# Dummy matmuls in TensorE's planned gaps, and two accumulator banks in rotation in place of three

## The chip, the cores and the metric

The chip is one Trainium2 (trn2). The program is written for one core: it is launched on all eight cores of the chip, each with its own slice of the batch and a copy of the weights, and no core talks to another. The metric is the device time of the slowest core in microseconds. The engines are TensorE (PE in the profile, its weight loads PEld), VectorE (DVE), ScalarE (ACT), GpSimd (POOL) and the DMA queues of SyncE (SP) and GpSimd.

## The reference

One layer of a hybrid streaming encoder. Each core handles one new stream of 4096 frames and two running streams of 64 frames, with model width 1024.

```
mod = silu(c) @ w_ada + b_ada                      # six vectors: shift, scale, gate, twice
hn = rms(x) * (1 + sc1) + sh1
q, f, iv, og, xr, gr = split(hn @ w_in)            # six slices of 512 columns
# group 1: 4 heads of 128, gated recurrence in chunks of 64 frames
fgate = lb + (1 - lb) * sigmoid(f)
S, o = chunkwise(S, silu(q), log(fgate), 1 - fgate, iv)
o_hg = rms_per_head(o) * hg_gain * silu(og)
# group 2: width-4 causal convolution, two gates, a linear scan, a gelu branch
xc = conv4(xr);  r, ig = sigmoid(blockdiag(xc));  h = scan(a(r), u(r, ig, xc))
o_rg = h * gelu(gr)
x = x + g1 * (concat(o_hg, o_rg) @ w_out)
hn2 = rms(x) * (1 + sc2) + sh2
x = x + g2 * (relu(hn2 @ w_up) ** 2 @ w_down)      # 1024 -> 4096 -> 1024
y = rms(x) * final_gain
```

## The kernel before, in words

The frames are cut into 17 groups: 16 of 256 frames and a last one of 128 (the two running streams). **Stage 1** (`phase1`) runs the norm, the input projection, both recurrent groups and the output projection for one group after another, and writes the result to a scratch tensor in memory. **Stage 2** (`phase2`) then reads it back group by group and runs the MLP, whose weights take the place of stage 1's weights and buffers (arenas A and B). Stage 2's weights can therefore only be loaded once stage 1 is done with each part.

The order of the work on each engine isn't the order of the code. `Sched` collects every operation with a cost written by hand (`mm` 0.00052 us a column, `act`, `ecost`) and its dependences, then `schedule` replays the list with these costs and gives each engine the operation that is ready first. On ScalarE it looks at six candidates and charges 2.0 us for a change of activation table. `emit` then writes each engine's list in that fixed order, with semaphore waits. An engine thus executes strictly in the planned order, whether or not the plan's clock is right. Two kinds of dependence matter here: data, and the reuse of a buffer or a PSUM bank, which must be read out before it is written again.

PSUM has eight banks. `bankA` gives out banks 0, 1 and 2 in rotation, `bankV` banks 3 and 4, bank 5 holds the recurrence's output, bank 6 scores and state updates, bank 7 transposes. In program order one group of stage 1 draws from `bankA` sixteen times: f (2), q (2), xr (2), gates (4), gr (2), og (2) and the per-head norm of o (2, the matmuls with `ones_bf`). f, q, xr, gr and og are made by `proj_pair`: 16 matmuls of 256 columns fill one bank, which ScalarE, and for q and og VectorE too, then read out. Stage 2 draws sixteen times a group, for the 16 pairs of the up projection; each is read out by one Relu on ScalarE and squared by GpSimd.

Names for a steady group: **norm** is two squares on ScalarE (L540, `xn<-xt`), a sum and a power on GpSimd (`stat`), a scaling on VectorE (`xn`, L550), 16 transposes (L530) and eight read-outs by ScalarE into `hnT`. **rgln** is the logarithm and exponential over `RB`, 1024 columns wide. **LF** is the logarithm that reads the per-head norm's bank. Logarithm and tanh need different activation tables. **conv** is 16 VectorE operations over `XB`/`RA`; a GpSimd cast hands its result to the gates' matmuls. Almost every matmul carries line L527, since one helper records them, every activation L538 or L540, and VectorE's fused operation L555.

Of the kernel before, what the change touches and what calls it, by code (L numbers as in the profile page):

```python
# [47 lines left out]
class Sched:  # L48

    def __init__(self, nc):  # L50
        self.nc = nc
        self.ops = {e: [] for e in ENGS}
        self.all_ops = []
        self.dma_tot = {}
        self.dma_last = {}
        self.dma_sems = {}
        self.stage = ""

    def _collect(self, op, reads, writes, after=()):
        eng = op.eng  # L60
# [72 lines left out]
    def schedule(self):  # L133
        import heapq
        ops = self.all_ops
        for o in ops:
            o.succ = []
            o.fin = None
            o.start = None
        for o in ops:  # L140
            preds = set(t[1] for t in o.deps) | set(o.order_deps)
            o.npred = len(preds)
            for p in preds:
                p.succ.append(o)
        ready = {e: [] for e in ENGS}

        def data_ready(o):
            dr = 0.0
            for t in o.deps:
                p = t[1]  # L150
                f = p.fin + SEM_LAT
                if f > dr:
                    dr = f
            for p in o.order_deps:
                if p.start > dr:
                    dr = p.start
            return dr

        for o in ops:
            if o.npred == 0:  # L160
                o.dr = 0.0
                heapq.heappush(ready[o.eng], (0.0, o.idx, o))
        free = {e: 0.0 for e in ENGS}
        dma_free = [0.0]
        DMA_BW = 230e3
        cur_set = [None]
        new_order = {e: [] for e in ENGS}
        n_done = 0
        total = len(ops)
        while n_done < total:  # L170
            best = None
            for e in ENGS:
                h = ready[e]
                if not h:
                    continue
                if e == "act":
                    cands = heapq.nsmallest(6, h)
                    bc = None
                    for (dr, idx, o) in cands:
                        est = max(free[e], dr)  # L180
                        if o.tset is not None and cur_set[0] is not None and o.tset != cur_set[0]:
                            est += TSWITCH
                        if bc is None or (est, idx) < (bc[0], bc[1]):
                            bc = (est, idx, o)
                    cand = bc
                else:
                    dr, idx, o = h[0]
                    cand = (max(free[e], dr), idx, o)
                if best is None or (cand[0], cand[1]) < (best[0], best[1]):
                    best = cand  # L190
            est, idx, o = best
            e = o.eng
            h = ready[e]
            if h[0][2] is o:
                heapq.heappop(h)
            else:
                h.remove((o.dr, o.idx, o))
                heapq.heapify(h)
            if e == "act" and o.tset is not None:
                cur_set[0] = o.tset  # L200
            o.start = est
            o.bind = None
            if new_order[e] and abs((new_order[e][-1].start + new_order[e][-1].cost) - est) < 1e-9:
                o.bind = ("eng", new_order[e][-1])
            else:
                for t in o.deps:
                    if abs(t[1].fin + SEM_LAT - est) < 1e-9:
                        o.bind = ("dep", t[1])
                        break
            free[e] = est + o.cost  # L210
            if o.dsem is not None:
                xs_ = max(est + o.cost + 0.8, dma_free[0])
                dma_free[0] = xs_ + o.nbytes / DMA_BW
                o.fin = dma_free[0] + 1.2
            else:
                o.fin = est + o.cost
            new_order[e].append(o)
            n_done += 1
            for sc in o.succ:
                sc.npred -= 1  # L220
                if sc.npred == 0:
                    sc.dr = data_ready(sc)
                    heapq.heappush(ready[sc.eng], (sc.dr, sc.idx, sc))
        self.ops = new_order
        self.est_time = max(o.fin for o in ops)
        self.est_busy = {e: sum(o.cost for o in new_order[e]) for e in ENGS}
# [91 lines left out]
def build_nc(n_prompt_groups=NPG, with_sample=True):  # L318
    nc = bass.Bass("TRN2", target_bir_lowering=False)
    S = Sched(nc)  # L320
# [39 lines left out]
    with ExitStack() as st:  # L360
# [128 lines left out]
        PB = [pst("pb%d" % i, [128, 512], F32) for i in range(7)]  # L489
        PB7 = pst("pb7", [128, 1024], BF16)  # L490
        r_PB = [Res("PB%d" % i) for i in range(8)]
        A_BANKS = (0, 1, 2)
        V_BANKS = (3, 4)
        BANKCFG = _os.environ.get("K_BANKS", "base")
        O_BANKS = (5,)
# [7 lines left out]
        def nxt(k, n):  # L503
            v = rot[k]
            rot[k] = (v + 1) % n
            return v

        def bankA():
            return A_BANKS[nxt("A", 3)]

        def bankV():
            return V_BANKS[nxt("V", 2)]
# [661 lines left out]
        for gi in range(NGRP):  # L1174
            phase2(gi)

        S.schedule()
        build_nc.last_sched = S
        S.emit(st, final_tokens=final_tokens)
# [71 lines left out]
```

How the kernel before makes its waits and increments, by code:

```python
        def run_engine(e, engobj, extra_final=None):  # L253
            waited = {}
            for o in self.ops[e]:
                need = {}
                for t in o.deps:
                    key, val = tokkey(t)
                    if val > need.get(key, 0):
                        need[key] = val
                for key, val in need.items():
                    if waited.get(key, 0) >= val:
                        continue
                    waited[key] = val
                    s = esem[key[1]] if key[0] == "e" else self.dma_sems[key[1]]
                    engobj.wait_ge(s, val)
                inst = o.fn(engobj)
                if o.dsem is not None:
                    inst.then_inc(self.dma_sems[o.dsem], 16)
                elif o.signal:
                    inst.then_inc(esem[e], 1)
            if extra_final:
                need = {}
                for t in extra_final:
                    key, val = tokkey(t)
                    if val > need.get(key, 0):
                        need[key] = val
                for key, val in need.items():
                    s = esem[key[1]] if key[0] == "e" else self.dma_sems[key[1]]
                    engobj.wait_ge(s, val)
```

## Time and profile before

| | us |
|---|---|
| two timed runs | 2399.38, 2412.19 |
| median | 2405.78 |
| the profiled execution, own time | 2408.83 |
| its span (slowest core, core 2) | 2406.8 |
| spans of the eight cores | 2389.1 to 2406.8 |
| mean granted TensorE clock | 0.852 to 0.858 |

A span runs from a core's first to its last instruction; the execution's own time is 2.0 us longer. All rows are those of core 2. "Busy" time of TensorE counts matmuls that are pipelined, so neighbours overlap: the spacing of their starts is what one costs. The clock is given as a share of 2.4 GHz, and it is granted at one of two levels, 1.0 (2.4 GHz) or 0.5 (1.2 GHz).

### The profile page before, as it was taken

What the parts mean: (1) busy time and instruction counts of PE and PEld (TensorE: products, weight loads), DVE (VectorE), ACT (ScalarE), POOL (GpSimd) and SP (SyncE); (2) the same over time, 40 slices, a digit from 0 to 9 for tenths busy, and PEclk for the clock granted to TensorE, in tenths of its full rate; (3) what the DMA queues carried; (4) which work ended last, traced back from release to release, by engine and by line L of the source; (5) the groups of instructions that cost most, each with busy time, mean ns of one, the idle gap of its engine ahead of it and who ended that gap; (6) DMA issues with size and microseconds to landing.
All of it is one profiled execution on the core that took longest, in us unless ns stands there. A gap on an engine that the chain in (4) does not pass through costs nothing.

```text
span 2406.8 us, 35921 instructions; the slowest of 8 cores (2389.1 to 2406.8 us)
## 1 busy us (share of the span) xinstructions
PE 1830.7 (76%) x11968; PEld 1134.4 (47%) x11968; DVE 824.7 (34%) x1408; ACT 971.4 (40%) x1776; POOL 956.4 (40%) x1448
## 2 busy tenths in 40 slices
PE   0365767767676767777662679999999999999997
PEld 0233444444344444444341446666666666666664
DVE  1233455666665555666653001111111111111111
ACT  0343565555555665555653212222222222222232
POOL 3233344444433344444422323444444344434434
PEclk9767777887777777887865789999999999999999
DMA  9946010000100101010003961101000001010000
GB/s 176 143 50 108 1 36 36 36 36 36 36 17 19 36 36 36 36 36 36 19 14 83 157 110 36 36 36 36 36 36 36 36 36 36 36 36 36 36 27 27
DMA packets 70484, 113.41 MB, mean 47 GB/s; under 512 B 5152, under 2 KB 48672, under 8 KB 70304
## 3 DMA queue, kind: packets, MB, share of 16 engines
q0 software_dynamic: 46912, 37.88, 11.8%
q1 hardware_dynamic: 23392, 73.24, 8.6%
q8 instruction: 99, 1.62, 0.3%
q14 instruction: 81, 0.66, 0.1%
HBM read 113.58 MB, written 35.41 MB: 62 GB/s over the span
## 4 chain that ended last, share of the span: by engine, by line
PE 53%; DMA 14%; issue 10%; ACT 9%; DVE 7%; POOL 7%; ACTq 0%; DVEq 0%; POOLq 0%; SPq 0%
PE ps_pb L527 51%; ACT sb_arenaB L538 5%; DMA sb_arenaB<-w_ada 3%; DVE sb_arenaB L555 3%; DMA sb_xt<-x_scratch 3%; POOL sb_arenaB L552 3%; DMA sb_arenaA<-w_down 3%; ACT sb_hnT L538 3%; DMA y<-sb_xt 2%; DMA sb_arenaB<-w_up 2%; PE ps_pb L530 2%; POOL sb_arenaB L562 2%; DVE sb_arenaB L562 2%; POOL sb_xt L562 1%; DMA sb_arenaA<-w_in 1%
## 5 line engine op out<-in xcount | busy, mean ns | idle before, releaser
L527 PE MATMUL ps_pb<-sb_arenaA,sb_arenaB 128*128 128x512 bf16 x2640 | 812.4, 386 | 81.6 <-DVE sb_arenaB L555 41.8
L538 ACT ACTIVATE sb_arenaB<-ps_pb 128x512 bf16<-128x512 f32 (+4 forms) x666 | 362.8, 569 | 684.2 <-PE ps_pb L527 582.5
L527 PE MATMUL ps_pb<-sb_hnT,sb_arenaA 128*128 128x256 bf16 (+1 forms) x2720 | 501.8, 323 | 85.4 <-ACT sb_hnT L538 48.1
L527 PE MATMUL ps_pb<-sb_arenaB 128*128 128x256 bf16 (+2 forms) x2576 | 459.1, 270 | 90.8 <-DVE sb_arenaB L555 60.6
L562 POOL TENSOR_TENSOR sb_arenaB<-sb_arenaB 128x512 bf16<-128x512 bf16 (+2 forms) x304 | 329.2, 1103 | 453.1 <-ACT sb_arenaB L538 242.2
L527 PE MATMUL ps_pb<-sb_hnT,sb_arenaB 128*128 128x256 bf16 (+1 forms) x2304 | 371.2, 275 | 61.2 <-DMA sb_arenaB<-w_up 34.2
L527 PEld LDWEIGHTS ps_pb<-sb_hnT,sb_arenaA 128*128 128x128 bf16 x2720 | 291.4, 115 | 212.9 <-issue 131.4
L527 PEld LDWEIGHTS ps_pb<-sb_arenaB 128*128 128x128 bf16 (+1 forms) x2576 | 247.2, 100 | 267.7 <-issue 155.5
L527 PEld LDWEIGHTS ps_pb<-sb_arenaA,sb_arenaB 128*128 128x128 bf16 x2640 | 253.7, 99 | 238.7 <-issue 132.4
L527 PEld LDWEIGHTS ps_pb<-sb_hnT,sb_arenaB 128*128 128x128 bf16 x2304 | 221.5, 101 | 184.4 <-issue 73.9
L562 POOL TENSOR_TENSOR sb_xt<-sb_xt,sb_arenaB 128x512 f32<-128x512 f32 x132 | 182.0, 1379 | 304.0 <-DVE sb_arenaB L562 292.4
L552 POOL TENSOR_SCALAR sb_arenaB<-sb_arenaB,sb_sm 128x128 bf16<-128x128 f32 (+1 forms) x528 | 241.5, 477 | 30.1 <-ACT sb_sm L538 14.0
L562 DVE TENSOR_TENSOR sb_arenaB<-ps_pb,sb_g2bc 128x512 f32<-128x512 f32 x66 | 44.1, 689 | 547.0 <-PE ps_pb L527 546.8
L555 DVE SCALAR_TENSOR_TENSOR sb_arenaB<-sb_arenaB 128x256 f32<-128x256 f32 (+4 forms) x148 | 110.9, 753 | 247.7 <-ACT sb_arenaB L538 247.5
L538 ACT ACTIVATE sb_hnT<-ps_pb,sb_modFM 128x256 bf16<-128x256 bf16 (+1 forms) x224 | 121.6, 543 | 123.4 <-DVE sb_modFM L552 41.1
L550 DVE TENSOR_SCALAR sb_xn<-sb_xt,sb_stat 128x1024 bf16<-128x1024 f32 x66 | 58.5, 887 | 297.2 <-POOL sb_stat L562 218.9
L530 PE MATMUL ps_pb<-sb_ident,sb_xn 128*128 128x128 bf16 x528 | 99.6, 263 | 76.5 <-DVE sb_xn L550 65.2
L565 POOL COPY sb_hc<-sb_arenaB 128x1 f32<-128x1 f32 x72 | 31.3, 435 | 308.4 <-DVE sb_arenaB L571 302.4
L555 DVE SCALAR_TENSOR_TENSOR sb_arenaB<-ps_pb,sb_sm,sb_arenaB 128x128 f32<-128x128 f32 x264 | 92.3, 350 | 104.6 <-PE ps_pb L527 66.9
L527 PE MATMUL ps_pb<-sb_arenaA,sb_hnT 128*128 128x512 bf16 x264 | 103.6, 480 | 28.1 <-DVE sb_arenaB L562 27.8
L540 ACT ACTIVATE sb_xn<-sb_xt 128x1024 bf16<-128x1024 f32 x66 | 69.4, 1052 | 128.6 <-DMA sb_xt<-x_scratch 120.1
L540 ACT ACTIVATE sb_arenaB<-sb_xt 128x1024 bf16<-128x1024 f32 x33 | 34.9, 1056 | 211.2 <-POOL sb_xt L562 211.2
(82 smaller groups left out, 1509.7 us busy)
## 6 DMA issues: line engine op xcount, KB each, us to landing
sb_xt<-xs SPq DMA_DIRECT2D x16, 1024.0 KB, 6.0
x_scratch<-sb_xt SPq DMA_DIRECT2D x16, 1024.0 KB, 4.2
sb_xt<-x_scratch SPq DMA_DIRECT2D x16, 1024.0 KB, 5.1
y<-sb_xt SPq DMA_DIRECT2D x16, 1024.0 KB, 4.4
sb_arenaB<-w_ada POOLq DMA_DIRECT2D x24, 512.0 KB, 10.3
sb_arenaB<-w_up POOLq DMA_DIRECT2D x8, 1024.0 KB, 37.7
sb_arenaA<-w_down POOLq DMA_DIRECT2D x8, 1024.0 KB, 29.2
sb_arenaA<-w_in POOLq DMA_DIRECT2D x6, 1024.0 KB, 29.3
```

What stands on the lines that cost most here:

```text
L527: S.op("pe", lambda e: e.matmul(out, lhsT=lhsT, rhs=rhs, start=start, stop=stop), reads, writes, cost=c)
L530: S.op("pe", lambda e: e.transpose(out, in_, ident[:]), list(reads) + [r_const], writes, cost=0.08)
L538: S.op("act", lambda e: e.activation(out=out, in_=in_, func=func, bias=bias, scale=scale), reads, writes, cost=c, tset=ts_, after=after)
L540: S.op("act", lambda e: e.activation(out=out, in_=in_, func=func, bias=bias, scale=scale, accum_out=accum), reads, writes, cost=c + 0.1, t ...
L550: S.op(eng, lambda e: e.tensor_scalar(out=out, in0=in0, scalar1=s1, scalar2=None, op0=op0), reads, writes, cost=c)
L552: S.op(eng, lambda e: e.tensor_scalar(out=out, in0=in0, scalar1=s1, scalar2=s2, op0=op0, op1=op1), reads, writes, cost=c)
L555: S.op("dve", lambda e: e.scalar_tensor_tensor(out=out, in0=in0, scalar=scalar, in1=in1, op0=op0, op1=op1), reads, writes, cost=ecost("dve ...
L562: S.op(eng, lambda e: e.tensor_tensor(out=out, in0=in0, in1=in1, op=op), reads, writes, cost=c)
L565: S.op(eng, lambda e: e.tensor_copy(out=out, in_=in_), reads, writes, cost=ecost(eng, nel(out), "ts"))
```

## The change

Two things change. After the schedule is made, a pass walks over TensorE's list. Wherever the plan's own clock (not the chip's) shows TensorE idle for at least 1.0 us before an operation that starts between 150 and 1250 us of plan time, it inserts `int((gap - 0.35) / 0.22)` dummy matmuls of 128x256. They multiply `RM`, a constant of ones and zeros, by the identity, write bank 2 and are read by nobody; their only wait is on the constants' set-up. So that bank 2 is free for them, `bankA` now rotates over banks 0 and 1 only. That is passed to the planner before it plans, so the order on every engine, in stage 2 also, comes out anew. The pass itself moves nothing else.

```diff
+        if self.filler is not None:
+            fn, ftok, fcost, t_lo, t_hi, gmin = self.filler
+            pe = []
+            prev_end = 0.0
+            for o in new_order["pe"]:
+                gap = o.start - prev_end
+                if t_lo < o.start < t_hi and gap >= gmin:
+                    n = int((gap - 0.35) / fcost)
+                    for _ in range(max(0, n)):
+                        f = _Op("pe", fn)
+                        f.deps = set([ftok])
+                        pe.append(f)
+                pe.append(o)
+                prev_end = o.start + o.cost
+            new_order["pe"] = pe
...
-        A_BANKS = (0, 1, 2)
+        A_BANKS = (0, 1, 2) if _os.environ.get("K_FILL", "1") != "1" else (0, 1)
...
-            return A_BANKS[nxt("A", 3)]
+            return A_BANKS[nxt("A", len(A_BANKS))]
...
+            fsrc = RM[:, 0:256]
+            fdst = PB[2][:, 0:256]
+            S.filler = (lambda e: e.matmul(fdst, lhsT=ident[:], rhs=fsrc, start=True, stop=True), r_const.w, 0.22,
+                        float(_os.environ.get("K_FILL_LO", "150")), float(_os.environ.get("K_FILL_HI", "1250")),
+                        float(_os.environ.get("K_FILL_GMIN", "1.0")))
```

In all 1240 dummy matmuls are inserted, at 127 places; a steady group has 68 of them, in runs of 13, 25, 3, 7, 15, 2 and 3.

TensorE, stage 1, from the end of one group's recurrence to the next group's projections f and q (`sb_hnT,sb_arenaA`), before. `sb_ones_bf` is the per-head norm, `sb_ident,sb_xn` the transposes.

```order
1148 L525 MATMUL ps_pb<-sb_arenaB 128x64
1149 L527 MATMUL ps_pb<-sb_hnT,sb_arenaA 128x256 x2
1150 L527 MATMUL ps_pb<-sb_arenaB,sb_ones_bf 128x256 x2
1151 L527 MATMUL ps_pb<-sb_hnT,sb_arenaA 128x256
1152 L530 MATMUL ps_pb<-sb_ident,sb_xn 128x128 x2
1153 L527 MATMUL ps_pb<-sb_hnT,sb_arenaA 128x256
1154 L530 MATMUL ps_pb<-sb_ident,sb_xn 128x128 x6
1155 L527 MATMUL ps_pb<-sb_hnT,sb_arenaA 128x256 x60
1156 L527 MATMUL ps_pb<-sb_arenaA,sb_arenaB 128x512 x4
```

The same place after the change.

```order
1083 L550 MATMUL ps_pb<-sb_hnT,sb_arenaA 128x256 x2
1084 L1204 MATMUL ps_pb<-sb_RM,sb_ident 128x256 x13
1085 L553 MATMUL ps_pb<-sb_ident,sb_xn 128x128 x8
1086 L550 MATMUL ps_pb<-sb_arenaB,sb_ones_bf 128x256 x2
1087 L1204 MATMUL ps_pb<-sb_RM,sb_ident 128x256 x25
1088 L550 MATMUL ps_pb<-sb_hnT,sb_arenaA 128x256 x32
1089 L550 MATMUL ps_pb<-sb_arenaA,sb_arenaB 128x512 x4
```

Before, projection matmuls begin among the transposes and all 64 run on without a break in the order. Now the first stand behind both per-head norms and 38 dummies, and only 32, the two pairs of f, come in one piece.

ScalarE at the same place in stage 1, before: the gates' last activations, the norm's squares (`sb_xn`), read-outs of gr, og and o, and the read-outs into `hnT`.

```order
299 L538 ACTIVATE sb_arenaB<-sb_arenaB,sb_prm 128x256
300 L538 ACTIVATE sb_arenaB<-ps_pb 128x512 x3
301 L540 ACTIVATE sb_xn,sb_stat<-sb_xt 128x1024
302 L538 ACTIVATE sb_arenaB<-ps_pb 128x512
303 L540 ACTIVATE sb_xn,sb_stat<-sb_xt 128x1024
304 L538 ACTIVATE sb_arenaB<-ps_pb 128x512
305 L538 ACTIVATE sb_arenaB<-sb_arenaB 128x1024
306 L538 ACTIVATE sb_arenaB<-ps_pb 128x512 x2
307 L538 ACTIVATE sb_hnT<-ps_pb,sb_modFM 128x256
```

And after.

```order
427 L563 ACTIVATE sb_xn,sb_stat<-sb_xt 128x1024
428 L561 ACTIVATE sb_arenaB<-sb_arenaB,sb_prm 128x256
429 L561 ACTIVATE sb_arenaB<-ps_pb 128x512
430 L563 ACTIVATE sb_xn,sb_stat<-sb_xt 128x1024
431 L561 ACTIVATE sb_arenaB<-ps_pb 128x512 x6
432 L561 ACTIVATE sb_hnT<-ps_pb,sb_modFM 128x256 x3
433 L561 ACTIVATE sb_arenaB<-sb_arenaB 128x1024
```

The norm's squares have moved ahead of most of the read-outs of gr, and on GpSimd and VectorE the norm's steps have moved ahead of the gelu's.

ScalarE in stage 2, before: the squares of the next group's norm (L540 on `sb_xn`) and the Relus (`sb_arenaB<-ps_pb 128x512`).

```order
880 L538 ACTIVATE sb_arenaB<-ps_pb 128x512 x6
881 L540 ACTIVATE sb_arenaB,sb_stat<-sb_xt 128x1024
882 L538 ACTIVATE sb_arenaB<-ps_pb 128x512 x3
883 L540 ACTIVATE sb_xn,sb_stat<-sb_xt 128x1024 x2
884 L538 ACTIVATE sb_arenaB<-ps_pb 128x512 x3
885 L538 ACTIVATE sb_arenaB<-ps_pb,sb_modFM 128x256
```

And after.

```order
757 L563 ACTIVATE sb_xn,sb_stat<-sb_xt 128x1024
758 L561 ACTIVATE sb_arenaB<-ps_pb 128x512
759 L563 ACTIVATE sb_xn,sb_stat<-sb_xt 128x1024
760 L561 ACTIVATE sb_arenaB<-ps_pb 128x512
761 L561 ACTIVATE sb_hnT<-ps_pb,sb_modFM 128x256 x3
762 L561 ACTIVATE sb_arenaB<-ps_pb 128x512
```

Three Relus in a row behind two squares have become one Relu between and one behind them.

## Rows read from the trace of the kernel before

**Rows 1.** The page: busy time of the engines, and the clock in 40 slices.
```profile
PE 1830.7 (76%) x11968; PEld 1134.4 (47%) x11968; DVE 824.7 (34%) x1408; ACT 971.4 (40%) x1776; POOL 956.4 (40%) x1448
PEclk9767777887777777887865789999999999999999
```

**Rows 2.** Windows, stage 1 and stage 2: length, then busy times, clock, DMA, GB/s.
```profile
150.00:1250.00 1100.00, 765.48 (x4696) 452.81 (x4697) 634.59 (x1114) 614.46 (x1061) 453.14 (x833) 0.77 0.12 34
1430.00:2399.00 969.00, 913.50 (x6288) 590.14 (x6288) 121.96 (x127) 267.21 (x519) 407.17 (x460) 0.98 0.09 34
```

**Rows 3.** Windows within one steady group, cut where the clock changes (same columns).
```profile
689.40:713.30 23.90, 15.58 (x109) 9.70 (x108) 21.71 (x33) 13.66 (x21) 11.45 (x17) 1.00 0.00 1
...
723.50:733.80 10.30, 9.33 (x44) 5.59 (x45) 4.37 (x13) 4.95 (x11) 6.17 (x17) 0.50 0.30 103
733.80:740.60 6.80, 4.65 (x50) 3.70 (x48) 3.80 (x5) 4.82 (x9) 3.03 (x4) 1.00 0.00 0
740.60:757.70 17.10, 11.34 (x62) 6.94 (x63) 2.64 (x3) 10.44 (x18) 1.14 (x2) 0.50 0.00 1
```

**Rows 4.** TensorE's waits in that group, 689.4 to 757.7: total, times, longest.
```profile
PE ps_pb L527 <- DVE sb_arenaB L555: 6.3, 4, 1.9
PE ps_pb L527 <- DVE sb_arenaB L562: 4.0, 4, 1.8
PE ps_pb L530 <- DVE sb_xn L550: 3.0, 1, 3.0
```

**Rows 5.** Timeline of ScalarE in that group: start, duration, what; idle before, releaser.
```profile
719.18 0.47 ACT L538 ACTIVATE sb_arenaB<-ps_pb,sb_prm 128x256 f32<-128x256 f32 x1
729.77 0.60 ACT L538 ACTIVATE sb_arenaB<-ps_pb 128x512 f32<-128x512 f32 x1 [2.90 <-PE ps_pb L527]
...
734.75 1.34 ACT L538 ACTIVATE sb_arenaB<-ps_pb 128x512 f32<-128x512 f32 x2 [3.40 <-PE ps_pb L527]
749.21 2.54 ACT L538 ACTIVATE sb_hnT<-ps_pb,sb_modFM 128x256 bf16<-128x256 bf16 x4 [1.47 <-PE ps_pb L530]
...
754.68 1.28 ACT L538 ACT_TABLE_LOAD   x1
755.97 1.06 ACT L538 ACTIVATE sb_arenaB<-sb_arenaB 128x1024 f32<-128x1024 f32 x1
756.93 0.58 ACT L538 ACTIVATE sb_arenaB<-ps_pb 128x512 f32<-128x512 f32 x1
...
787.45 0.47 ACT L538 ACTIVATE sb_arenaB<-ps_pb,sb_prm 128x256 f32<-128x256 f32 x1
```

**Rows 6.** Timeline of TensorE: projection matmuls at the lower clock.
```profile
724.99 3.17 PE L527 MATMUL ps_pb<-sb_hnT,sb_arenaA 128*128 128x256 bf16 x14
```

**Rows 7.** Timeline of VectorE and GpSimd in stage 1, steady group.
```profile
737.57 2.36 POOL L562 TENSOR_TENSOR sb_arenaB<-sb_arenaB 128x1024 f32<-128x1024 f32 x1 [7.90 <-DVE sb_arenaB L555]
...
700.42 2.28 DVE L571 TENSOR_TENSOR_SCAN sb_arenaB<-sb_RM,sb_arenaB 128x1024 f32<-128x1024 bf16 x1
703.20 1.21 DVE L562 TENSOR_TENSOR sb_arenaB<-sb_arenaB 128x1024 f32<-128x1024 f32 x1
703.43 2.12 POOL L562 TENSOR_TENSOR sb_xt<-sb_xt,sb_arenaB 128x512 f32<-128x512 f32 x1 [8.30 <-DVE sb_arenaB L562]
705.53 5.36 POOL L552 TENSOR_SCALAR sb_arenaB<-sb_arenaB,sb_sm 128x128 bf16<-128x128 f32 x7
713.45 1.89 DVE L552 TENSOR_SCALAR sb_arenaB<-sb_arenaB,sb_pp 128x256 f32<-128x256 f32 x2
715.26 1.26 DVE L555 SCALAR_TENSOR_TENSOR sb_arenaB<-sb_arenaB,sb_pp 128x256 f32<-128x256 f32 x3
```

**Rows 8.** Stage 2, 1430 to 2399: TensorE's waits for ScalarE.
```profile
PE ps_pb L527 <- ACT sb_arenaB L538: 41.4, 30, 3.4
```

**Rows 9.** Stage 2: timeline of TensorE and ScalarE around one such wait.
```profile
1647.08 3.11 PE L527 MATMUL ps_pb<-sb_hnT,sb_arenaB 128*128 128x256 bf16 x27
1652.60 0.60 PE L527 MATMUL ps_pb<-sb_hnT,sb_arenaB 128*128 128x256 bf16 x4 [2.42 <-ACT sb_arenaB L538]
...
1649.79 1.06 ACT L540 ACTIVATE sb_xn<-sb_xt 128x1024 bf16<-128x1024 f32 x1 [7.55 <-DMA sb_xt<-x_scratch]
...
1651.89 1.55 ACT L538 ACTIVATE sb_arenaB<-ps_pb 128x512 bf16<-128x512 f32 x3
```

**Rows 10.** Stage 2: the window just after another such wait (columns as in Rows 2).
```profile
1774.80:1778.20 3.40, 3.40 (x16) 2.21 (x17) 1.76 (x2) 0.78 (x2) 3.40 (x4) 0.51 0.01 2
```

More of the change, by code:

```diff
@@ L57, in __init__ @@
         self.stage = ""
+        self.filler = None
     def _collect(self, op, reads, writes, after=()):
@@ L223, in schedule @@
                     heapq.heappush(ready[sc.eng], (sc.dr, sc.idx, sc))
+        if self.filler is not None:
+            fn, ftok, fcost, t_lo, t_hi, gmin = self.filler
+            pe = []
+            prev_end = 0.0
+            nfill = 0
+            for o in new_order["pe"]:
[4 more added lines that the diff above has]
+                        f = _Op("pe", fn)
+                        f.cost = fcost
+                        f.deps = set([ftok])
+                        f.desc = "filler"
+                        f.start = prev_end
+                        f.fin = prev_end + fcost
+                        pe.append(f)
+                        nfill += 1
+                pe.append(o)
+                prev_end = o.start + o.cost
+            new_order["pe"] = pe
+            self.nfill = nfill
         self.ops = new_order
@@ L1175, in build_nc @@
             phase2(gi)
+        if _os.environ.get("K_FILL", "1") == "1":
+            t_end_p1 = 0.0
+            fsrc = RM[:, 0:256]
[3 more added lines that the diff above has]
+                        float(_os.environ.get("K_FILL_GMIN", "1.0")))
         S.schedule()
```

## The prediction

> **What bounds the kernel now.** Read the page first: TensorE is the busiest engine with 76% of the span, and its clock falls into two halves, 6 to 8 tenths up to about slice 21 and 9 after [rows 1]. The windows by stage say the same: in stage 1 TensorE is busy 765 of 1100 us at a mean clock of 0.77, in stage 2 it is busy 914 of 969 us at 0.98 [rows 2]. So stage 2 is bound by TensorE. Stage 1 is bound by a loop through all engines, repeated every 68.27 us: the same gate activation starts at 719.18 and at 787.45 [rows 5]. Next cut one such group where the clock changes. The clock is low for 10.3 us in which TensorE is busy 9.33, and for 17.1 us in which it is busy 11.34 [rows 3]. Last, the waits: most are 2 us or less and are ended by VectorE, the longest is 3.0 us, for the norm's `xn` [rows 4].
>
> What a low clock costs can be read twice. 14 projection matmuls take 3.17 us at the low clock, 0.21 us from start to start with the last one's pipeline tail taken off [rows 6]; 27 take 3.11 us at the high one, 0.11 us each [rows 9]. Each low-clock matmul thus costs 0.10 us more, where it is on the path. It is on the path in the first low stretch: ScalarE waits 2.90 and then 3.40 us for projection banks there [rows 5]. It is mostly not in the second, where ScalarE's read-outs into `hnT` pace TensorE.
>
> **The dummies themselves.** 68 in a steady group cost 68 x 0.11 = 7.5 us of TensorE at the high clock and 14.3 us at the low one. They stand where the plan has gaps, and the real waits sit at the same dependences, since VectorE, ScalarE and GpSimd run slower than planned. The run of 15 stands where TensorE waits for the conv's cast, through a conv whose operations take 0.42 to 0.95 us [rows 7]: 15 x 0.21 = 3.2 us hide in about 7. The run of 25 stands where f now waits for a bank through a table load of 1.28 us and activations of 1.06 and 0.58 us [rows 5], besides ScalarE's last four read-outs of 2.54: 25 x 0.21 = 5.3 us hide in 5.4. I cost all 1240 at nothing. If that cover were gone everywhere the price would be 1240 x 0.11 = 136 us to 260 us; neither end is near what the gaps show. Nor do I credit them with much: each run starts as soon as TensorE falls idle and is over before the wait ends, so the 4 us and more that are left idle before the gates and gr remain.
>
> **Two banks in stage 1, first leg** (first gate activation, 719.18, to the last `hnT` read-out, 749.21 + 2.54 = 751.75: 32.6 us). Before, the norm's statistics stand on GpSimd behind the gelu's addition of 2.36 us, which waits for the gr read-out [rows 7], and TensorE then waits 3.0 us for `xn` [rows 4]. In the new order the squares stand ahead of these read-outs, in the 2.90 us in which ScalarE is idle anyway. The wait of 3.0 us goes; what is late next is og's matmuls and then ScalarE itself. So 29.6 us. If the clock also stays high, the 35 or so projection matmuls of the first low stretch give back 35 x 0.10 = 3.5: 26.1 us. If it gets no better and gr starts 1 us later behind the state matmuls: 30.6.
>
> **Second leg** (751.75 to the next gate activation, 787.45: 35.7 us). This leg has the new coupling. With three banks, the bank of f's first pair was read out long ago. With two it is the bank of the per-head norm, free only when LF has read it, which needs the logarithm table. Counted from the last `hnT` read-out, with the durations of [rows 5, 7]: table 1.28, rgln 1.06, LF 0.58, bank free at 2.9. The first pair 16 x 0.11 = 1.8 to 16 x 0.21 = 3.4, the second behind it: done at 6.4 to 9.7. ScalarE meanwhile finishes rgln and LF and loads tanh (until 6.6); f's tanh done at 7.6 to 10.2; table 1.28; four logarithms of 0.5: 10.9 to 13.5. This is earlier than before, since f's two pairs now come together. Scan 2.28 and a small step 0.3, subtraction 1.21, exponentials 2.5, table 1.28, q's tanh 0.6, VectorE's product with the bank 0.7: 19.8 to 22.4. On VectorE this product stands behind the output projection's read-out, which waits on GpSimd for an addition of 2.12 us and four multiplications of 0.77: so 20 to 22 rather than the earlier end. Only now is a bank free for xr, which before ran while q was still waiting. Its 32 matmuls are interleaved with 24 of 512 columns (iv and the rest of the output projection): 32 x 0.11 + 24 x 0.22 = 8.8, up to 29 to 31. Read-outs 1.1. Conv until the first cast: four operations of 0.95, seven of 0.42, three state updates of 0.35: 7.8. Cast and gates' matmul 1.0. Sum 39 to 41, and with about a microsecond of low-clock work in f and a few handovers 41.7 us, 6.0 more than before; bounds 38.5 and 44.
>
> Together a steady group takes 29.6 + 41.7 = 71.3 us, +3.0. Bounds: 26.1 + 38.5 = 64.6 (-3.7) and 30.6 + 44 = 74.6 (+6.3). There are about 14 such hand-overs in stage 1: +42 us, from -52 to +88.
>
> **Two banks in stage 2.** Here the order helps. Before, three Relus become ready together and stand behind two squares of the next norm; all three banks are full and TensorE waits 2.42 us [rows 9]. This happens 14 times with 1.8 to 3.4 us, most of the 41.4 us that TensorE waits for ScalarE in this stage [rows 8]. After some of these waits the clock falls for 3.4 us [rows 10], 30.7 us in the stage, at half speed some 10 to 15 us lost. In the new order one Relu stands between the squares and the banks fill at different times. I take off 20 us of waits and 8 us of clock: -28. The bounds: -45, if nearly all of it goes, and +50, if two banks are too few: ScalarE takes 1.55 us for three Relus, so a bank is unreadable for some 0.4 us beyond what two matmuls of the down projection cover; eight batches in 16 groups give 8 x 16 x 0.4 = 51.
>
> **The sum.** Against the profiled execution's own time of 2408.8: 2408.8 + 42 - 28 = 2423, which is 3.0 us above the median when nothing changes, so 2420.
>
> **Rivals.** *The dummies keep the clock up.* In steady groups the clock falls right where TensorE's work is thin [rows 3], and thin places are what they fill. The Trainium skill, TensorE: Matmul & The Clock Gate, Part 1, says that "the default state is throttled, and activity releases the throttle". By that rule both low stretches would turn high; the first one, low with TensorE busy 9.33 of 10.3 us after a thinner stretch [rows 3], agrees that what went before decides. The time from rows: 64.6 us a group would give -52, and with stage 2's -28 some 2408.8 - 80 - 3 = 2326; with half of the stretches turned, 14 x -1.5 = -21, 2357. Against it: the dummies come in bursts at the start of waits, and the longest gap of the new order lies behind the shortest cover. I give it 15%, at 2345.
>
> *The xr chain is longer than I have it.* Slower: its place is q's tanh, xr, conv, gates; its price 6.3 us a group or more, +88 and no gain in stage 2: 2408.8 + 88 - 3 = 2494; with stage 2's gain 2466. It decides once the second leg passes 43.5 us. For it: VectorE is busy 21.7 of 23.9 us in the stretch of the conv [rows 3], and the conv now shares VectorE with the state updates. Against it: iv and the output projection now lie beside xr, not after it. 25%, at 2475.
>
> *Two banks starve stage 2.* The Trainium skill, TensorE: Matmul & The Clock Gate, "A second HAM failure mode: psum-queue depth-cycling", describes short idle times between matmul groups in which the clock falls again and again. The trace agrees in that the clock falls behind such waits [rows 10]. In rows: +50 in place of -28 gives 2498. 5%.
>
> *The dummies are on the path.* If a third of them are, 1240 / 3 x 0.11 to 0.21 us is +45 to +87: 2465 to 2507. 5%.
>
> *The bank change is neutral* (nothing moves the loop, since f comes earlier by as much as xr comes later): 2408.8 - 28 - 3 = 2378; this lies within 2% and belongs to the forecast's case, which has 50%.
>
> **Chances and range.** 2% (48 us, about what a measurement of this kernel can tell from no change) lies at 2358 and 2454. Faster: most of the first rival, 0.13. Slower: the 25%, the two 5% cases and little of the forecast's own, 0.31, less what of them stays under 2454, so 0.29. Same: 0.58. The range reaches from half of the warm case to the xr chain with no gain in stage 2: 2345 to 2490.
>
> **What would show it.** Gate activations 71 us apart, and more than 73 or less than 66 for the rivals. A run of f's 32 matmuls that starts with a wait for ScalarE's LF; no 3.0 us wait for `xn`; xr's matmuls right after q's product. The clock of stage 1 at 0.75 to 0.80; at 0.9 the first rival holds. In stage 2, waits of 2 us for ScalarE rare and a sum of 20 us. I am wrong if TensorE's real waits are elsewhere than the dummies, if GpSimd's additions hold the xr chain, or if the load of the next group lands so late in stage 2 that two banks fill while ScalarE waits for it.

## The result and the profile after

| | before | after |
|---|---|---|
| median, us | 2410.26 (8 runs) | 2354.33 (9 runs) |
| the profiled execution, own time | 2408.83 | 2352.84 |
| spans of the eight cores | 2389.1 to 2406.8 | 2321.8 to 2351.2 |
| mean granted clock | 0.852 to 0.858 | 0.923 to 0.933 |

The ratio is 0.978, with a 95% interval of 0.976 to 0.979: faster by 2.2%, where the forecast was 2420 us and no change. In some executions the cores of one die show a lower clock and take some per cent longer; they are left out of the ratios and of all times in the sections below. All rows of after are those of core 7, the slowest. Its page first, with the lines that answer to [rows 1], the dummies' own group, and the two transfers that a group makes at its end (KB each, us from issue to landing).

```profile
PE 1859.0 (79%) x13208; PEld 1198.9 (51%) x13208; DVE 800.3 (34%) x1408; ACT 979.6 (42%) x1774; POOL 942.4 (40%) x1448
...
PEclk9778988988999999999987899999999999999999
...
L1204 PE MATMUL ps_pb<-sb_RM,sb_ident 128*128 128x256 bf16 x1240 | 174.6, 292 | 0.0
...
sb_xt<-xs SPq DMA_DIRECT2D x16, 1024.0 KB, 5.3
x_scratch<-sb_xt SPq DMA_DIRECT2D x16, 1024.0 KB, 4.0
```

Windows of after: both stages, as in [rows 2], and one steady group cut where the clock changes, as in [rows 3].

```profile
150.00:1250.00 1100.00, 818.77 (x6068) 538.18 (x6067) 624.44 (x1196) 632.06 (x1136) 458.59 (x857) 0.89 0.13 37
1430.00:2340.00 910.00, 862.26 (x5976) 550.01 (x5975) 121.40 (x117) 263.80 (x491) 372.35 (x431) 1.00 0.10 34
834.10:844.30 10.20, 7.36 (x37) 4.08 (x38) 6.88 (x19) 8.18 (x18) 8.19 (x23) 0.50 0.00 0
844.30:898.90 54.60, 40.68 (x325) 27.57 (x323) 32.03 (x52) 31.00 (x49) 20.69 (x32) 1.00 0.11 39
```

The mean clock of stage 1 went from 0.77 to 0.89. Of the two low stretches that [rows 3] shows one is left, 10.2 us long, in the gates; the one in which ScalarE's read-outs paced TensorE is gone. Timeline of ScalarE in that group, as [rows 5]: the gate activation that opens it, the last read-outs into `hnT`, the table load, and the next group's gate activation.

```profile
835.44 1.04 ACT L561 ACTIVATE sb_arenaB<-ps_pb,sb_prm 128x256 f32<-128x256 f32 x2 [7.16 <-PE ps_pb L550]
...
856.93 2.54 ACT L561 ACTIVATE sb_hnT<-ps_pb,sb_modFM 128x256 bf16<-128x256 bf16 x4 [0.36 <-PE ps_pb L553]
859.49 1.28 ACT L561 ACT_TABLE_LOAD   x1
...
900.18 1.04 ACT L561 ACTIVATE sb_arenaB<-ps_pb,sb_prm 128x256 f32<-128x256 f32 x2 [7.16 <-PE ps_pb L550]
```

The group takes 900.18 - 835.44 = 64.7 us. Its first leg, up to 856.93 + 2.54 = 859.47, is 24.0 us, its second 40.7. TensorE's waits in it (841 to 906), as [rows 4]:

```profile
PE ps_pb L550 <- DVE sb_arenaB L578: 5.3, 6, 2.0
PE ps_pb L550 <- POOL sb_arenaB L588: 3.4, 2, 2.8
PE ps_pb L550 <- ACT sb_arenaB L561: 2.4, 1, 2.4
PE ps_pb L550 <- DVE sb_arenaB L585: 2.0, 3, 0.9
PE ps_pb L553 <- ACT sb_hnT L561: 1.5, 1, 1.5
PE ps_pb L553 <- DVE sb_arenaB L585: 1.5, 1, 1.5
```

The wait of 3.0 us for `xn` is not there. GpSimd's timeline shows why: both of the norm's powers now run ahead of the gelu's addition of 2.35 us, where [rows 7] had that addition and the statistics behind it.

```profile
844.00 0.56 POOL L585 TENSOR_TENSOR sb_stat<-sb_stat,sb_nhalf 128x1 f32<-128x1 f32 x1
...
847.96 0.56 POOL L585 TENSOR_TENSOR sb_stat<-sb_stat,sb_nhalf 128x1 f32<-128x1 f32 x1
850.69 2.35 POOL L585 TENSOR_TENSOR sb_arenaB<-sb_arenaB 128x1024 f32<-128x1024 f32 x1 [2.17 <-DVE sb_arenaB L578]
```

TensorE's timeline shows what the dummies do. Each run (L1204) is over before the wait that it stands in: 2.78 us are left behind the 15, 1.54 us behind the 13 and 2.38 us behind the 25.

```profile
830.16 1.81 PE L1204 MATMUL ps_pb<-sb_RM,sb_ident 128*128 128x256 bf16 x15
834.76 0.58 PE L550 MATMUL ps_pb<-sb_arenaB,sb_wbd 128*128 128x256 bf16 x2 [2.78 <-POOL sb_arenaB L588]
...
853.10 1.58 PE L1204 MATMUL ps_pb<-sb_RM,sb_ident 128*128 128x256 bf16 x13
856.22 0.61 PE L553 MATMUL ps_pb<-sb_ident,sb_xn 128*128 128x128 bf16 x8 [1.54 <-ACT sb_hnT L561]
...
857.19 2.89 PE L1204 MATMUL ps_pb<-sb_RM,sb_ident 128*128 128x256 bf16 x25
862.47 3.85 PE L550 MATMUL ps_pb<-sb_hnT,sb_arenaA 128*128 128x256 bf16 x32 [2.38 <-ACT sb_arenaB L561]
```

Where the 55 us came from, as means over the eight cores (2398.3 to 2342.9 us of span), cut at the first square of each group's norm: up to group 2, -9.0; the 13 groups up to group 15, -33.4; from there to stage 2's group 2, -13.5; stage 2's next 13 groups, -4.7; the end, +5.2. So it is stage 1, in which the forecast had a loss, and the passage into stage 2; stage 2's own gain is lost again at the end.

### The profile page after: what moved, and what is told of

It reads as the page before. It is cut to its first block, busy times and chain, and to the rows that moved or that the text cites. A ratio compares the mean times of both kernels' runs of the same rounds, so it can differ in the third digit from the quotient of the medians.

```text
span 2351.2 us, 38505 instructions; the slowest of 8 cores (2321.8 to 2351.2 us)
## 1 busy us (share of the span) xinstructions
PE 1859.0 (79%) x13208; PEld 1198.9 (51%) x13208; DVE 800.3 (34%) x1408; ACT 979.6 (42%) x1774; POOL 942.4 (40%) x1448
## 4 chain that ended last, share of the span: by engine, by line
PE 46%; DMA 12%; issue 12%; DVE 9%; ACT 9%; POOL 9%; DVEq 0%; POOLq 0%; ACTq 0%; SPq 0%
PE ps_pb L550 44%; ACT sb_arenaB L561 5%; DMA sb_arenaB<-w_ada 4%; POOL sb_arenaB L575 4%; DVE sb_arenaB L578 4%; POOL sb_xt L585 3%; DMA sb_arenaA<-w_down 3%; DVE sb_arenaB L585 2%; ACT sb_hnT L561 2%; DVE sb_arenaB L594 2%; DMA sb_xt<-x_scratch 2%; DMA sb_arenaB<-w_up 2%; PE ps_pb L553 2%; ACT L561 2%; DMA y<-sb_xt 1%
## 5 line engine op out<-in xcount | busy, mean ns | idle before, releaser
L550 PE MATMUL ps_pb<-sb_arenaA,sb_arenaB 128*128 128x512 bf16 x2640 | 782.6, 383 | 76.4 <-DVE sb_arenaB L578 35.2
L561 ACT ACTIVATE sb_arenaB<-ps_pb 128x512 bf16<-128x512 f32 (+5 forms) x666 | 363.7, 570 | 786.6 <-PE ps_pb L550 691.8
L585 POOL TENSOR_TENSOR sb_arenaB<-sb_arenaB 128x512 bf16<-128x512 bf16 (+2 forms) x304 | 317.7, 1054 | 493.5 <-ACT sb_arenaB L561 260.1
L550 PE MATMUL ps_pb<-sb_arenaB 128*128 128x256 bf16 (+2 forms) x2576 | 452.1, 268 | 69.4 <-DVE sb_arenaB L578 51.3
L550 PE MATMUL ps_pb<-sb_hnT,sb_arenaA 128*128 128x256 bf16 (+1 forms) x2720 | 440.1, 291 | 49.6 <-ACT sb_arenaB L561 39.1
L550 PEld LDWEIGHTS ps_pb<-sb_hnT,sb_arenaA 128*128 128x128 bf16 x2720 | 270.0, 105 | 162.0 <-issue 71.6
L575 POOL TENSOR_SCALAR sb_arenaB<-sb_arenaB,sb_sm 128x128 f32<-128x128 f32 (+1 forms) x528 | 234.1, 457 | 227.1 <-ACT sb_sm L561 105.5
L1204 PE MATMUL ps_pb<-sb_RM,sb_ident 128*128 128x256 bf16 x1240 | 174.6, 292 | 0.0
L1204 PEld LDWEIGHTS ps_pb<-sb_RM,sb_ident 128*128 128x128 bf16 x1240 | 126.5, 104 | 26.8 <-issue 1.2
L553 PE MATMUL ps_pb<-sb_ident,sb_xn 128*128 128x128 bf16 x528 | 85.1, 228 | 59.3 <-ACT sb_hnT L561 26.6
## 6 DMA issues: line engine op xcount, KB each, us to landing
sb_arenaA<-w_down POOLq DMA_DIRECT2D x8, 1024.0 KB, 30.6
```

The lines of the kernel that those rows point to most:

```text
L550: S.op("pe", lambda e: e.matmul(out, lhsT=lhsT, rhs=rhs, start=start, stop=stop), reads, writes, cost=c)
L553: S.op("pe", lambda e: e.transpose(out, in_, ident[:]), list(reads) + [r_const], writes, cost=0.08)
L561: S.op("act", lambda e: e.activation(out=out, in_=in_, func=func, bias=bias, scale=scale), reads, writes, cost=c, tset=ts_, after=after)
L575: S.op(eng, lambda e: e.tensor_scalar(out=out, in0=in0, scalar1=s1, scalar2=s2, op0=op0, op1=op1), reads, writes, cost=c)
L585: S.op(eng, lambda e: e.tensor_tensor(out=out, in0=in0, in1=in1, op=op), reads, writes, cost=c)
L1204: S.filler = (lambda e: e.matmul(fdst, lhsT=ident[:], rhs=fsrc, start=True, stop=True), r_const.w, 0.22, float(_os.environ.get("K_FILL_LO" ...
```

## The experiments

The theory after the result: the order with two banks is faster by itself, and the dummies add to it by the clock. The rival: the order loses what was forecast and the dummies more than pay for it. The table holds every run. "us" is the median; "group" is the period of a steady group of stage 1, then its two legs as in the prediction (means over eight cores and the steady groups), "low" the time at the low clock in one group, "stage 2" the time of its 13 middle groups. The ratio is to before on the same chip.

| kernel | us | ratio (95%) | group | legs | low | stage 2 |
|---|---|---|---|---|---|---|
| before | 2409.5 | 1 | 68.2 | 32.4 / 35.7 | 30.6 | 794.1 |
| after | 2354.2 | 0.978 (0.976 to 0.979) | 64.9 | 24.1 / 40.8 | 11.3 | 789.4 |
| two_banks_only | 2377.0 | 0.989 (0.986 to 0.992) | 66.4 | 24.9 / 41.5 | 26.5 | 786.3 |
| tiny_dummies | 2377.8 | 0.989 (0.986 to 0.991) | 66.2 | 24.8 / 41.4 | 25.9 | 788.2 |
| double_dummies | 2349.9 | 0.978 (0.976 to 0.980) | 65.0 | 24.3 / 40.7 | 6.6 | 786.9 |
| long_runs_only | 2362.0 | 0.983 (0.981 to 0.985) | 65.2 | 24.4 / 40.8 | 15.8 | 790.3 |
| three_banks_dense | 2364.3 | 0.983 (0.978 to 0.989) | 65.7 | 30.2 / 35.5 | 13.6 | 787.3 |
| three_in_stage2 | 2348.0 | 0.976 (0.974 to 0.978) | 64.9 | 24.2 / 40.7 | 10.7 | 782.8 |
| norm_first_three_banks | 2404.5 | 0.998 (0.997 to 1.000) | 64.7 | 29.1 / 35.7 | 24.9 | 825.0 |
| norm_first_dummies | 2365.2 | 0.984 (0.982 to 0.986) | 62.3 | 27.2 / 35.1 | 9.8 | 826.4 |
| s1_norm_first | 2366.9 | 0.981 (0.976 to 0.986) | 64.8 | 29.2 / 35.6 | 25.0 | 790.3 |
| s1_norm_first_dummies | 2330.4 | 0.965 (0.961 to 0.968) | 62.1 | 27.2 / 35.0 | 9.2 | 791.6 |
| s1_norm_first_f_held | 2348.5 | 0.974 (0.971 to 0.976) | 63.0 | 30.9 / 32.1 | 20.6 | 790.5 |
| s1_norm_first_f_held_dummies | 2322.3 | 0.962 (0.959 to 0.965) | 61.5 | 29.4 / 32.0 | 4.3 | 792.8 |
| two_banks_norm_late | 2440.1 | 1.013 (1.010 to 1.017) | 70.2 | 34.2 / 35.9 | 34.6 | 790.0 |
| two_banks_norm_late_dummies | 2421.1 | 1.006 (1.004 to 1.008) | 69.6 | 33.8 / 35.8 | 21.2 | 784.4 |

The time of s1_norm_first rests on two executions alone, 2359.5 and 2374.3 us.

### The two halves of the change

**two_banks_only.** The new order without a dummy.

```diff
-        if _os.environ.get("K_FILL", "1") == "1":
+        if False:
             t_end_p1 = 0.0
```

> The changed kernel without the dummy matmuls: banks 0 and 1 in rotation, the same order on every engine. Theory clock (the dummies keep TensorE's clock up and that is where the time comes from): the steady group of stage 1 goes back above the 68.2 us of before, to 69 to 72, with 20 us or more of each group at the low clock, and the whole takes 2400 to 2450 us. Theory order (the new order that two banks bring is what is faster, and the dummies only fill waits): the group stays at 65 to 66 us and the whole at 2350 to 2365 us.

Measured 2377.0 us and a group of 66.4, between the ranges of the two theories on record. So both halves are at work: the order alone takes 33 us off the mean span, and the dummies a further 22 us. The rival is dead: the order is no loss.

The 33 us aren't all in the steady groups. The norm's new place moves its first square within a group, so here the cut is at the first gate activation of a group. Up to group 2 the order loses 7.5 us; from there to group 15 it gains 22.1; from group 15 of stage 1 to the first square of stage 2's group 2 it gains 15.4 (253.5 us for 268.8); stage 2's 13 groups give 7.8, and the end takes 4.5 back. The passage into stage 2 is shorter in every kernel with two banks in stage 1 (247.5 to 257.9 us), wherever the norm stands, than in every one with three (261.0 to 271.1; means over eight cores). No run here tells why.

**tiny_dummies.** The same 1240 dummies, 16 columns wide.

```diff
-            fsrc = RM[:, 0:256]
-            fdst = PB[2][:, 0:256]
+            fsrc = RM[:, 0:16]
+            fdst = PB[2][:, 0:16]
```

> The same 1240 dummies at the same 127 places, but with 16 columns in place of 256, so that there are as many instructions and nearly no work for the array. Theory clock: as without dummies, 2400 to 2450 us, since it is the work in them that counts. If it is instead enough that TensorE has instructions in flight, or if the dummies help by keeping its queue going, 2350 to 2365 us.

Measured: 2377.8 us, the same time as without dummies. So the instructions themselves neither cost nor give; what gives is the work in them. The window of stage 1 of two_banks_only, then of tiny_dummies:

```profile
150.00:1250.00 1100.00, 693.67 (x4760) 429.39 (x4758) 612.15 (x1136) 617.21 (x1082) 458.31 (x853) 0.79 0.13 36
```

```profile
150.00:1250.00 1100.00, 724.80 (x5909) 479.54 (x5955) 611.57 (x1130) 615.51 (x1077) 459.09 (x851) 0.78 0.13 36
```

The clock is 0.79 and 0.78 in these, and 0.89 with 256 columns. What the dummies give is the clock's.

**double_dummies and long_runs_only.** Twice as many in the same gaps (2578), and only those in planned gaps of 3 us and more (920; 13, 25 and 15 in a steady group).

```diff
# double_dummies
-            S.filler = (lambda e: e.matmul(fdst, lhsT=ident[:], rhs=fsrc, start=True, stop=True), r_const.w, 0.22,
+            S.filler = (lambda e: e.matmul(fdst, lhsT=ident[:], rhs=fsrc, start=True, stop=True), r_const.w, 0.11,
# long_runs_only
-                        float(_os.environ.get("K_FILL_GMIN", "1.0")))
+                        float(_os.environ.get("K_FILL_GMIN", "3.0")))
```

> The changed kernel with twice the dummies at each place, 2578. Of a steady group's real waits the one before the gates was 2.8 us behind 15 dummies, the one before f 2.4 us behind 25. Theory cover (there is still idle time behind the runs, and more of it filled keeps the clock up through the gates and gr): low clock below 5 us a group, 2340 to 2352 us. Theory on the path (the waits behind the runs are now shorter than the second half of the dummies): 25 more take 2.7 us for 2.4, 15 more 1.6 us for 2.8, 13 more 1.4 for 1.5, so near nothing from these, but up to 1.5 us a group from the short runs: 2355 to 2375 us.

> The changed kernel with dummies only in planned gaps of 3 us and more, 920 in place of 1240: of the seven runs of a steady group the three of 13, 25 and 15 stay. Theory long gaps (the clock falls behind the long idle stretches): no difference, 2350 to 2360 us, low clock 10 to 13 us a group. Theory even cover (the short runs are needed too): 2360 to 2375 us with 15 to 25 us low.

Doubling takes the low clock from 11.3 to 6.6 us a group, and the group from 64.9 to 65.0. It costs nothing, and what low clock it removes was worth nothing to the group; the whole is 4 us shorter, within the scatter of a ratio. The window of stage 1 of double_dummies has TensorE busy 922 of 1100 us at 0.95:

```profile
150.00:1250.00 1100.00, 922.34 (x7389) 657.47 (x7433) 624.98 (x1188) 635.47 (x1140) 465.38 (x865) 0.95 0.13 37
```

The three long runs alone leave 15.8 us of low clock a group, take 2362.0 us and give about 60% of the gain (13 of the 22 us in the mean span), so the short runs are needed too.

### Three banks, and the norm first

**three_banks_dense.** The order of before untouched, 1151 dummies in planned gaps of 0.6 us and more, each into a bank whose last reader is done.

```diff
+                        rf = max([r.fin for r in last] + [0.0])
+                        if rf + 0.3 < prev_end and (pick is None or rf < pick[0]):
+                            pick = (rf, b, last)
...
+            S.filler = (dict((b, mkf(b)) for b in range(7)), r_const.w, 0.15, 150.0, 1180.0, 0.6, (5, 6, 0, 1, 2))
```

> The order of the kernel before, with its three banks, and 1151 dummies of 256 columns in its own planned gaps of 0.6 us and more; each writes a PSUM bank that has been read out and isn't written again yet. Theory clock: the clock of stage 1 rises as with two banks, low stretches of 10 to 15 us a group in place of 31, and the group falls below 68 us, to 64 to 66: 2345 to 2370 us. Theory order: no change, 2400 to 2415 us. A third reading, that the dummies need the longer gaps of the two-bank order to do anything: 2390 to 2410 us with the clock at 0.8.

Measured: a group 2.5 us shorter and 2364.3 us (2358.0 to 2373.8). So dummies need no bank of their own.

**three_in_stage2.** After, with three banks in rotation in stage 2 alone.

```diff
+            if in_s2[0]:
+                return (0, 1, 2)[nxt("A", 3)]
             return A_BANKS[nxt("A", len(A_BANKS))]
...
+        in_s2[0] = True
+        rot["A"] = 0
         for gi in range(NGRP):
```

> The changed kernel with three banks in rotation in stage 2 and two with dummies in stage 1. If the order that two banks bring in stage 2 saves time, as the prediction had it (28 us), this is slower than the changed kernel by 15 to 30 us, 2370 to 2385 us. If stage 2 gained nothing from it, as the traces of all cores suggest (60.7 us a group against 61.1), the time is that of the changed kernel within 7 us, 2348 to 2362 us.

Measured: 6 us less than after in the mean span, within the scatter of a ratio, but in the places where it should be (stage 2 782.8 for 789.4, the end 135.5 for 140.9). Two banks are no gain in stage 2.

**norm_first_three_banks and norm_first_dummies.** In the plan of before, the norm of the next group waits for the load of its rows. The planner gives store and load, one behind the other, 6.6 us each (1 MB at `DMA_BW` and 2.0 us); they take 4.0 and 5.3 us on the chip (page, above). With two banks the rest of the planned group is 4.8 us longer, the load is in time, and the norm slips ahead of the gelu. A truer rate does the same with three banks.

```diff
-        DMA_BW = 230e3
+        DMA_BW = 450e3
```

> The kernel before with its three banks and no dummies; one number in the planner is changed, the bandwidth of a DMA, from 230 to 450 GB/s in its units, so that it believes the next group's x to be there earlier and plans the norm's squares and statistics ahead of the gelu, as the two-bank order does. Theory norm first (two banks alone are 1.8 us a group faster because the first leg no longer ends in the chain gelu, statistics, transposes; the bank coupling itself costs about 5.7 us in the second leg): the first leg falls from 32.4 to 25 to 27 us and the second stays at 35.7, so a group takes 61 to 63 us and the whole 2310 to 2345 us. Theory leg 2 (what the first leg gains the second gives back, since another chain, the conv and q, then ends last): 66 to 68 us a group, 2370 to 2405 us.

> The same with 1094 dummies of 256 columns in planned gaps of 0.6 us and more, each into a bank that has been read out. If clock and order are two separate gains, as with two banks (1.5 us a group from the dummies on top of the order), this is 15 to 35 us faster than the same kernel without dummies, 2280 to 2325 us. If the shorter group already keeps the clock up, within 8 us of it.

The group fell by 3.5 us, to 64.7, and with dummies by 2.4 more. It lies between the two theories on record: the first leg shrank to 29.1 us and not to 25 to 27, but the second gave nothing back. Stage 2 lost 31 us, which neither theory had: the rate reorders it too. So the whole stayed at 2404.5 us. The dummies took off 39 us, a little more than expected, from a kernel that was slower than expected: 2365.2 for 2280 to 2325.

**s1_norm_first and s1_norm_first_dummies.** So the rate was changed for stage 1's operations alone.

```diff
+        self.dma_bw = 450e3
...
+        o.bw = self.dma_bw
...
-                dma_free[0] = xs_ + o.nbytes / DMA_BW
+                dma_free[0] = xs_ + o.nbytes / o.bw
...
+        S.dma_bw = 230e3
         for i in range(8):
             dma("pool", wu[...
```

> Three banks, no dummies, the planner's DMA rate raised to 450 for the operations of stage 1 alone and left at 230 for those of stage 2, so that stage 2 keeps the order of before in all but some hundred places. Theory (the loss of the run with the rate raised throughout, 31 us, is stage 2's changed order and nothing else): the stage-1 group is 64.7 us as there (first leg 29.1, second 35.7), stage 2 is back at 61.1 a group, and the time is 2408 - 44 = 2364 us, ratio 0.98. Rival (the slower stage 2 comes from the state in which stage 1 leaves the transfers and buffers, not from the order): stage 2 stays near 63.5 a group, time 2400, ratio 0.997.

> The kernel before this one with 1136 dummies in the planner's gaps of 0.6 us and more of stage 1 (window 100 to 1100 of the plan), into banks whose last reader is done. Theory (order and clock add up, whatever the number of banks): stage-1 group 62.3 us, some 39 us off the time of the same kernel without dummies: 2325 us, ratio 0.965, below the changed kernel's 0.978. Rival (the two gains overlap, both fill the same idle time of the first leg): 10 us off at most, ratio 0.976 or more.

Both as the theory had it: stage 2 is back at 790 us, and the version with dummies takes 2330.4 us, below after. Its window of stage 1:

```profile
150.00:1250.00 1100.00, 841.23 (x6062) 532.15 (x6060) 667.62 (x1217) 648.95 (x1158) 486.55 (x883) 0.91 0.14 38
```

**s1_norm_first_f_held and its dummies.** Each of f's matmuls made to need all of `hnT`, as they stand with two banks.

```diff
-                       [r_w_of_col(col0), r_hnT[k]], [r_PB[a]])
+                       [r_w_of_col(col0), r_hnT[k]] + list(hold), [r_PB[a]])
...
-                a = proj_pair([512 + (2 * hp + i) * 128 for i in range(2)], N, wi, rwi)
+                a = proj_pair([512 + (2 * hp + i) * 128 for i in range(2)], N, wi, rwi, hold=r_hnT)
```

> As the three-bank kernel with the raised rate in stage 1, and each matmul of `f` made to need all eight `hnT`, so that none stands between the transposes, as in the two-bank order. Theory (what is left between the first legs of 29.1 and 24.9 us is `f`'s matmuls and their wait for each `hnT` between the transposes): first leg 25 to 26, second leg 36 to 40 since `f` comes later; group 62 to 65. Rival (the rest is the work that the two-bank rotation moved out of the leg, `g_r` and `g` last): the first leg stays at 28 or more and the group at 64.7 or more.

> The same with 1348 dummies. Theory (dummies give 1.5 to 2.5 us a group in any order, by the clock): 25 to 39 us less than without them, ratio 0.955 to 0.97. Rival: dummies now stand where `f` waits and delay it: no gain over the kernel without them.

The theory of this run fell as stated: the first leg rose from 29.2 to 30.9 us, and the second fell by 3.5. The planner put eight of iv's 512-column matmuls into the first leg, where two or three were, and took f's seven out. The group is 1.8 us shorter all the same, and the low clock in the second leg went from 12.0 to 6.7 us. Why is open. With dummies this is the fastest kernel, 2322.3 us, 26 less than without, as expected. Its page:

```profile
PE 1858.3 (80%) x13316; PEld 1201.8 (52%) x13316; DVE 820.6 (35%) x1408; ACT 974.9 (42%) x1776; POOL 934.2 (40%) x1448
...
PEclk9868889999999999999998899999999999999999
```

### The run that tells the two effects of two banks apart

**two_banks_norm_late and its dummies.** Two banks, with the norm held in the plan where before has it; no wait is added.

```diff
+                if mi_sh == 0 and late[0] is not None:      # last gelu square
+                    S.all_ops[-1].order_deps.append(late[0])
...
+                if mi_sh == 0 and late[1] is not None:      # gelu addition
+                    S.all_ops[-1].order_deps.append(late[1])
...
+                        late[0] = S.all_ops[-2]
                         tt("pool", raf, raf, ref, ALU.add, r_RE, r_RA)
+                        late[1] = S.all_ops[-1]
```

> Two banks in both stages, no dummies, and the next group's norm held in the plan behind the last gelu square and the gelu addition, where the order of before has it (no wait is added, only the order changes). Theory (the step of the forecast that failed counted two banks as a loss with the norm left where it stood; what turned the sign is the norm's new place): the stage-1 group rises from the 66.4 us of the two-bank order by the 3.4 us that the norm first is worth with three banks, to about 70, and the time to 2378 + 48 = 2425 us, ratio 1.007, about the forecast. Rival (the two-bank rotation itself makes the short first leg, by where it puts the matmuls, and the norm's place adds little): group 66.4 to 67.5, time 2378 to 2393 us, ratio under 0.995.

> The same with 1276 dummies of the changed kernel's kind. Theory (a dummy fills low-clock waits, and the later norm leaves more of them): 1.5 to 3 us less a group, 24 to 45 us less than without dummies, ratio 0.985 to 0.997. Rival (the dummies' worth is tied to the order with the norm first): 10 us off at most.

Measured 2440.1 us, a group of 70.2: two banks with the norm behind the gelu are slower than before. The group is what the theory said, the whole 15 us more. TensorE's wait for `xn` is back (waits, 841 to 911), and so is GpSimd's old sequence, the addition and behind it the statistics (timeline):

```profile
PE ps_pb L550 <- DVE sb_xn L573: 2.9, 1, 2.9
```

```profile
837.19 2.35 POOL L585 TENSOR_TENSOR sb_arenaB<-sb_arenaB 128x1024 f32<-128x1024 f32 x1 [11.62 <-DVE sb_arenaB L578]
839.51 0.42 POOL L575 TENSOR_SCALAR sb_stat<-sb_stat 128x1 f32<-128x1 f32 x2
839.89 1.46 POOL L585 TENSOR_TENSOR sb_stat<-sb_stat,sb_nhalf 128x1 f32<-128x1 f32 x2
```

With its dummies it takes 2421.1 us, 19 less, though a group gains only 0.6 us; the expected 24 to 45 us was too much. Of the 16 us in the mean span 5.6 are in stage 2's 13 groups, where no dummy stands.

The four kernels without dummies make a square (us per group):

| | norm late | norm first | worth of norm first |
|---|---|---|---|
| three banks | 68.2 | 64.8 | -3.4 |
| two banks | 70.2 | 66.4 | -3.8 |
| price of two banks | +2.0 | +1.6 | |

The columns aren't quite alike, since the planner rearranges the rest with every change. The norm's first square comes 16.7 and 12.3 us after the first gate activation with three banks (late, first), and 14.1 and 6.8 us with two; and with two banks and the norm late, twelve matmuls of the output projection start in the first leg, where before had none. The prices are those of whole orders.

## Why the prediction was wrong, step by step

**What bounds the kernel.** Right. Stage 1 is the loop through all engines, and the whole gain is in it.

**The dummies cost nothing.** Right: tiny_dummies against two_banks_only, and doubling. They stand in the waits and end before them, as the timeline shows.

**The dummies give nothing.** Wrong, by some 22 us. I argued that a run ends before its wait does, so that idle time stays. It does stay (2.78 and 2.38 us), but the clock rose from 0.79 to 0.89 nevertheless. The mark that I had set for the rival of the clock was 0.9. The Trainium skill, TensorE: Matmul & The Clock Gate, Part 1, has that the throttled state is the default and activity releases it; the trace agrees in stage 1, 0.79 without work in the dummies and 0.89 with it. The price of the clock in a group was also off: I had up to 3.5 us for the first leg alone, and measured -0.8 and -0.7 for the two legs.

**The norm's wait goes, 3.0 us.** Right: the norm ahead of the gelu is worth 3.4 us with three banks, 3.8 with two.

**Second leg 41.7 us.** Right: 41.5 without dummies, 40.8 with them. The chain holds too: f starts 3.0 us after the last read-out into `hnT` (2.9 in the sum), and xr's last matmul starts at 33 (29 to 31). But its +6.0 us isn't the price of two banks: with two banks and the norm late the leg is 35.9 us. It begins with the last read-out into `hnT`, so it grows when the norm alone moves forward and f cannot follow.

**First leg 29.6 us.** This is the step that failed: 24.9 without dummies. I took the wait of 3.0 us off the old leg and held that og's matmuls are late next, so that the rest of the leg stays. It doesn't, since the new order puts og's matmuls behind the first transposes. Before, all 64 matmuls of gr and og start ahead of the first transpose, which comes 22.6 us into the leg; with two banks 32 do, and it comes at 13.0. From there to the last read-out it is 12.0 us, before 9.8.

What I had computed is the leg with three banks and the norm first, 29.2 us (s1_norm_first). There 58 of the 64 stand ahead of the first transpose, which comes at 17.4, and from there it is 11.8 us. So the 4.3 us between these two legs all lie ahead of the first transpose, where TensorE is busy 9.9 us for 13.8, and where the norm's first square comes 5.5 us sooner. They don't lie among the transposes, where seven matmuls of f stood. I kept the first leg of three banks and added the second leg of two, but the planner gives these two together only with another order. Two banks thus cost +1.6 to +2.0 us a group where I had +6.0, and with the norm's -3.4 to -3.8 the sign turns. What brings the norm so far forward with two banks, their rotation or the later gates, no run tells.

**Stage 2, -28 us.** Wrong in size: -7.8 with two_banks_only and -4.7 with after. The wait that I looked at did shrink, from 41.4 us in 30 waits [rows 8] to 22.6, as forecast, and the low clock went from 20.5 to 3.0 us. Other waits took its place (TensorE's waits of after, 1430 to 2340):

```profile
PE ps_pb L550 <- ACT sb_arenaB L561: 22.6, 43, 1.9
PE ps_pb L550 <- POOL sb_arenaB L585: 12.6, 21, 2.1
PE ps_pb L553 <- ACT sb_arenaB L561: 5.7, 7, 0.8
PE ps_pb L553 <- DVE sb_xn L573: 3.8, 7, 0.9
```

Before, TensorE waited 1.3 us for GpSimd's squares in this stage; now 12.6. All idle time of TensorE in the 13 groups fell by 7.3 us, not by 20, and the end, where TensorE is bound too, lost 5.2. The 17 us less at the low clock left no mark in the time that can be told from this.

**The sum.** I had +42 for stage 1 and -28 for stage 2. Up to stage 2's group 2 the order alone gave -30 and with dummies it was -56; stage 2 and the end together gave -3.3 and +0.5. The forecast had no term for the passage into stage 2, which gave 15.4 of the 30. Two banks, the norm late and dummies take 2421.1 us, close to the 2420 of the forecast, but that is chance: the legs are 33.8 and 35.8 us, not 29.6 and 41.7.

## What to carry to other kernels

Where a planner writes the order, taking away one resource changes the order everywhere. Run the resource with the old order and the new order with the old resource, apart, and look for the planner's input that the new order happens to correct: here a transfer rate set too low was worth 3.4 us in every group. When a boundary cuts a loop into legs, count the instructions in each leg before and after, since work that moves over the cut is a gain in one leg and a loss in the other. Dummy work is worth only the part of the low clock that is on the path: here 13 to 17 us a group turned to the high clock were worth 0.6 to 2.7 us, and the next 5 us nothing.

## What the runs showed of the hardware that was not expected

Even 2578 dummies, with TensorE busy 922 of 1100 us, made the kernel no slower (2349.9 for 2354.2 us). And dummies of 256 columns that leave 1.5 to 2.8 us of the long waits idle raised the mean clock of stage 1 from 0.79 to 0.89, so that a gap needn't be full for the clock to gain. The clock itself bought little. Over six pairs of kernels that differ in the dummies alone, the dummies took away 13.4 to 17.0 us of low clock a group and shortened it by 0.6 (two banks, norm late), 1.5 (two banks, norm first; f held), 2.5 (before's order), 2.4 and 2.7 us (norm first with three banks, the rate changed throughout and in stage 1 alone).
